# Eight-core hybrid encoder layer: POOL subtracts the rows of sums after the remainders of two more weight tiles

## The diff under test

POOL's loop over the weight tiles up to the attention called `differences(j)` straight after the lo of conv tile 4+j. Now it is called two tiles later: behind the lo of the fill and of the next tile of `UNITS` (for most stages the next conv tile, for stage 7 the tiles z0 and z1). What is computed, and on which engine, is the same. Both differences of a stage and the lo of the two tiles stay on POOL.

```diff
             for u in range(2, U_BACK):
                 if not lo_on_vector(u):
                     lo_of(u)
-                if UNITS[u][0] == "conv" and UNITS[u][1] >= X0:
-                    differences(UNITS[u][1] - X0)
+                for j in range(NX):
+                    if u == UNIT["conv", X0 + j] + 2:
+                        differences(j)
 
             pool.wait_ge(S["setup"], 3)
```

## The program it belongs to

```python
h = rms_norm(x, norm_mix_pre)
proj = h @ w_in                                    # q, k, v, z, xbc, dt
xbc = silu(depthwise_conv(xbc, conv_w, conv_b))    # width 5, centred
dt = softplus(dt_raw + dt_bias); a = -exp(a_log)
# one scan per direction, in chunks
a_cs  = cumsum(dt * a)                             # the sums, per head
seg   = a_cs[..., :, None] - a_cs[..., None, :]    # rows of sums minus columns
decay = exp(where(lower, seg, -inf))
y_diag = einsum(C B^T, decay, x * dt)
states = einsum(B, decay_states, x * dt)           # passed on from chunk to chunk
y = y_diag + y_off + x * d_skip
y = rms_norm(y * silu(z))
...
mix = concatenate([attn, y]) @ w_out               # attn: neighbourhood attention
x = x + rms_norm(mix)
x = x + rms_norm((gelu(conv(h2 @ w_gate)) * (h2 @ w_up)) @ w_down)
```

## Baseline

| | |
|---|---|
| median of 3 runs | 660.11 us (659.16 to 660.35) |
| profiled execution, time | 660.21 us |
| profiled execution, span of the slowest core (core 3) | 658.2 us (all cores 650.1 to 658.2) |
| PE busy | 597.4 us (91%) |
| DVE busy | 511.4 us (78%) |
| ACT busy | 291.3 us (44%) |
| POOL busy | 228.0 us (35%) |
| POOL, `differences`: eight of 86x1032 | 15.6 us, idle before them 137.1 us, until the DMA |

### One profiled run, no edit

One profiled execution on the slowest core, in us unless ns is written; L12 is line 12 of the kernel. 1 busy time (PEld: TensorE's weight loads), 2 busy tenths in 40 slices (PEclk: granted clock), 3 DMA queues, 4 the chain that ended last, 5 costly groups with the idle time before them and its releaser, 6 DMA issues.

```text
span 658.2 us, 10278 instructions; the slowest of 8 cores (650.1 to 658.2 us)
## 1 busy us (share of the span) xinstructions
PE 597.4 (91%) x3996; PEld 546.6 (83%) x3996; DVE 511.4 (78%) x824; ACT 291.3 (44%) x509; POOL 228.0 (35%) x126
## 2 busy tenths in 40 slices
PE   1489989999999999999699998979899999999994
PEld 0179888989999989999696778978799999999983
DVE  0895786489568797797978677767888888988885
ACT  3533336443244342433536576656444343334433
POOL 2551333440404303123265230001455555555551
PEclk9998989999999999999998777998999999999998
DMA  8600122411222221221336204671355566556641
GB/s 234 193 1 0 65 65 72 111 55 48 72 54 68 70 59 42 55 66 53 101 97 170 57 14 160 179 207 65 127 176 178 192 192 190 173 179 168 184 133 64
DMA packets 29024, 72.24 MB, mean 110 GB/s; under 512 B 2544, under 2 KB 13616, under 8 KB 28976
## 3 DMA queue, kind: packets, MB, share of 16 engines
q1 hardware_dynamic: 25868, 69.45, 35.6%
q10 hardware_dynamic: 3108, 2.13, 1.2%
HBM read 70.49 MB, written 1.08 MB: 109 GB/s over the span
## 4 chain that ended last, share of the span: by engine, by line
PE 44%; DVE 35%; issue 8%; ACT 8%; DMA 4%; POOL 0%; SPq 0%; ACTq 0%; DVEq 0%
PE bank L517 10%; PE bank L519 10%; PE bank L518 10%; DVE working L1672 6%; DVE normalised_rounded L1276 5%; DVE working L1301 4%; DVE working_rounded L1680 3%; ACT normalised_rounded L952 3%; DVE working L1673 2%; DMA weights<-w_proj 2%; DVE inputs L1288 2%; DMA inputs<-x 2%; DVE working L1674 2%; PE bank L670 2%; ACT working_rounded L1246 1%
## 5 line engine op out<-in xcount | busy, mean ns | idle before, releaser
L517 PE MATMUL bank<-normalised_rounded,weights_rounded 128*128 128x344 f32 (+4 forms) x480 | 157.2, 328 | 6.1 <-DVE weights_rounded L1276 3.4
L519 PE MATMUL bank<-normalised_rounded,weights_rounded 128*128 128x344 f32 (+4 forms) x480 | 153.3, 319 | 0.0
L518 PE MATMUL bank<-normalised_rounded,weights_rounded 128*128 128x344 f32 (+4 forms) x480 | 153.3, 319 | 0.0
L1709 POOL TENSOR_TENSOR normalised_rounded<-normalised,normalised_rounded 128x1024 fp32r<-128x1024 f32 x41 | 98.7, 2408 | 156.1 <-ACT normalised_rounded L952 156.1
L1301 DVE SCALAR_TENSOR_TENSOR working<-working 128x684 f32<-128x684 f32 (+2 forms) x88 | 91.0, 1034 | 15.4 <-ACT working L1021 13.1
L517 PEld LDWEIGHTS bank<-normalised_rounded,weights_rounded 128*128 128x128 f32 x480 | 91.9, 191 | 10.4 <-issue 4.6
L517 PE MATMUL bank<-inputs_rounded,normalised_rounded 128*128 128x258 f32 (+1 forms) x336 | 97.1, 289 | 2.0 <-POOL normalised_rounded L1709 2.0
L952 ACT CAST normalised_rounded<-normalised 128x1024 fp32r<-128x1024 f32 (+1 forms) x82 | 81.8, 1001 | 32.9 <-PE bank L519 32.4
L519 PE MATMUL bank<-inputs_rounded,normalised_rounded 128*128 128x258 f32 (+1 forms) x336 | 94.6, 281 | 0.0
L518 PE MATMUL bank<-inputs_rounded,normalised_rounded 128*128 128x258 f32 (+1 forms) x336 | 94.3, 281 | 0.0
L518 PEld LDWEIGHTS bank<-normalised_rounded,weights_rounded 128*128 128x128 f32 x480 | 91.9, 191 | 2.8
(11 more groups left out here) (229 smaller groups left out, 1167.4 us busy)
## 6 DMA issues: line engine op xcount, KB each, us to landing
normalised<-w_gu SPq DMA_DIRECT2D x44, 512.0 KB, 4.4
weights<-w_proj SPq DMA_DIRECT2D x32, 512.0 KB, 3.7
normalised<-w_down_rows SPq DMA_DIRECT2D x22, 512.0 KB, 3.6
normalised<-w_out_tiles SPq DMA_DIRECT2D x16, 384.0 KB, 4.0
inputs<-x SPq DMA_DIRECT2D x6, 688.0 KB, 12.6
working<-sums_by_head ACTq DMA_DIRECT2D x6, 346.7 KB
working<-bias SPq DMA_DIRECT2D x8, 192.0 KB, 3.0
working<-bias SPq DMA_DIRECT2D x8, 144.0 KB, 2.3
```

The source lines that it names most:

```text
L517: mm(out, hi_w, hi, start=first, stop=False)
L518: mm(out, hi_w, lo, start=False, stop=False)
L519: return mm(out, lo_w, hi, start=False, stop=last)
L1709: tt(unit_lo(u), unit_raw(u), unit_hi(u).bitcast(F), ALU.subtract).then_inc(S["lo_pool"], 1)
```

## A guess before measuring

PE was taken to set the time in the scan's stages, except behind stage 7, where it waits for DVE. The sum was 660.1 - 4.1 = 656.0 us, taken as 656.2 us, range 654.6 to 658.6 us.

## Timing with the edit

Change in run time: -0.87%.

In four executions each the kernel went from 659.73 us (659.16 to 660.35) to 654.70 us (654.49 to 655.16): ratio 0.9913, 95% interval 0.989 to 0.9937. Run again beside the last experiment it took 656.05 us where the kernel before took 659.91 us: ratio 0.9946, interval 0.9925 to 0.9968. So the change brings 0.5% to 0.9%, by these two ratios 3.6 to 5.7 us of 660. Executions in which the cores of one die were disturbed are left out of all medians, means and ratios here.

What follows compares the result with a forecast made beforehand.

Steps and rivals of the forecast that it cites:

- The collision: DVE's four conv taps beside POOL's two remainders: 7.91 us instead of 3.80 us, an excess of 4.1 us from mutual hold-up.
- The place: Behind stage 7 PE waits 5.0 us for DVE; about 4 us of that go as DVE leaves its taps earlier.
- The remainders are hidden while POOL waits: In stage 7 the second remainder ends at about 301.1 us, ahead of the DMA at 303.60 us, so differences are not delayed.
- what the first remainder costs DVE is taken from DVE's idle time: In stage 7 the first early remainder's cost to DVE comes out of its 4.09 us idle before the others' states.
- the strongest way to slower: Earlier remainders slow DVE's silu and weighting, costing PE some 0.3 us in each of seven stages, stage 7 waits staying: 662 us.
- The stages before gain nothing, as there PE is the limit.: In the scan's stages before 7 PE sets the time and hardly waits, so the change gains nothing there.

Runs made afterwards that it cites:

- the last experiment: Against the kernel before, only the differences of stages 4 to 7 moved two tiles later, those of 0 to 3 left; 656.47 us, ratio 0.9956.

## Afterwards

### Why the prediction was right on the collision and low on the gain

- **The collision.** The prediction read the 7.91 us of DVE's four taps, 3.8 us where POOL is idle, as DVE and POOL holding each other up, with POOL's two remainders of weight tiles (4.69 us) in just those microseconds. Shown: after the change the taps take 3.83 us, in stages 1 to 7 and on all cores. With POOL made to do 4.96 us of other subtractions there and the remainders still early, the taps took 5.63 us and the time was 657.71 us.
- **The place.** The prediction gave the gain to stage 7 alone, behind which PE waited 5.0 us for DVE. Right for the main part: moving the differences of stage 7 alone brought the mean core from 653.3 to 650.0 us, as much as the whole change (649.8 and 650.0 us). This is the main cause: the time between PE's states of tiles 6 and 7 fell from 26.92 to 22.90 us on the core that was slowest before, and to 22.9 us on every core; the mean over the cores of the profiled executions fell by 26.4 - 22.9 = 3.5 us. It followed the taps: after the change, with one of the two remainders left behind the differences, with POOL kept busy beside the taps, and before the change, 3.83, 4.81, 5.63 and 7.91 us of taps stood beside 22.90, 23.81, 24.66 and 26.92 us. Before the change that held to 0.1 us on five of the eight cores; on three it was 0.4 to 1.5 us longer than the taps explain, and there TensorE's granted clock had fallen in that stretch (0.87 to 0.94).
- **The remainders are hidden while POOL waits.** The differences were not delayed, as forecast. They came earlier, at 300.29 instead of 303.60 us (2.5 us earlier if measured from the states of tile 6), since DVE's shorter taps in stage 6 let ScalarE ask for the rows of sums at 286.41 instead of 291.19 us. That what the first remainder costs DVE is taken from DVE's idle time held in stage 7, where the addition in `masses` took 2.90 us instead of 0.68 us and 4.08 us of idle time were still left. It failed in stage 4: there the remainder holds up `y_of` and with it the `silu` that comes ahead of DVE's idle time, and PE waits 1.5 us for it, on all cores. The prediction had named this as the strongest way to slower, at some 0.3 us a stage.
- **"The stages before gain nothing, as there PE is the limit."** This step failed in both directions. The loss is the larger: on the mean of the cores the time from the states of tile 2 to those of tile 3 rose from 23.5 to 24.9 us with the wait just named. In stages 4 to 6, the three behind it, the taps became 2.8 to 5.0 us shorter, but from states to states they gained only 0.3 us together, as DVE had its idle time there and PE did set the time. The old collisions cost something on a few cores: in the kernel before, one core of eight waited 0.9 us for the `silu` of stage 6, and with stage 7 alone moved two did, with taps of 9.25 and 9.11 us. With the full change no core has such a stage.
- **The size.** Forecast was 656.2 us, a gain of 3.9 us; the first comparison, of four executions each, gave 654.70 us, 5.0 us less than before, and by its ratio 0.9913 of 660.1 us, 654.4 us. The step that failed is the rest of the sum: it took 4.1 us in stage 7, read on one core, and put everything else at nothing. On the slowest cores of the two profiled executions stage 7 gave 4.0 us as forecast. Beside it stood 0.7 us from stages 4 to 6, 1.5 us that the slowest core was earlier at the states of tile 0, 0.1 us behind stage 7 and 1.4 us lost in new waits, together 0.9 us more. Why the slowest core was earlier at tile 0 no run here settles. By executions (34 of the kernel before) the mean core gained 3.5 us, and the slowest of the eight, 4.6 us above the mean before, lay 2.9 us above it after, 1.7 us more.
- **What was luck.** In a second comparison, five later executions against 13 of the kernel before, the changed kernel took 656.05 us, 3.9 us less than before by the medians and 3.6 us by the ratio, as forecast. But the mean core gained only 3.1 us there, and the slowest lay 4.1 us above it; the 1.4 us lost in new waits were not in the sum, and what made up for them was not either. In single executions of the full change the slowest core lay 2.4 to 5.7 us above the mean. So much of the 1.7 us of the first comparison, which has four executions, can be chance; how much stays open.

### What to carry to other kernels

Where POOL and DVE both read SBUF, place POOL's work in DVE's idle time: idle time of POOL ahead of a wait is worth filling only if the engine beside it is idle or has slack there. Look for a DVE instruction that takes a multiple of its usual duration without an idle row; the excess is what can be had, but only as far as another engine waits for it: here 3.5 us in stage 7 and 0.3 us in three other stages with as long a collision. Judge a kernel on eight cores by the mean core as well as by the slowest: here the two moved by 3.5 and 5.1 us in the first comparison, by 3.1 and 3.6 us in the second.

### What the runs showed of the hardware

A DVE instruction that met two POOL instructions back to back was held up by both: 4.93 us instead of 0.94 us, ending 0.75 us after the second. In the kernel before, that was so in stages 4 to 7 on all eight cores, with 0.7 us each time. It goes the other way too: a POOL remainder that began at 289.43 us, 0.26 us after DVE's `silu` (1.22 us long), took 3.23 us instead of 2.39 us.

Between the states of tiles 6 and 7, where PE waited for DVE, TensorE's granted clock was 0.87 to 0.94 on four of the eight cores before, and 1.00 on all eight in every kernel with the differences of stage 7 moved. Busy time by stretch of the slowest core before, then after (us, busy and count of each engine, granted clock, DMA):

```profile
300.00:320.00 20.00, 16.80 (x138) 16.59 (x137) 17.36 (x28) 7.76 (x12) 6.56 (x3) 1.00 0.29 86
320.00:360.00 40.00, 36.40 (x264) 31.01 (x263) 33.64 (x94) 21.26 (x55) 22.41 (x20) 0.96 0.40 115
...
300.00:320.00 20.00, 18.80 (x159) 18.52 (x158) 18.07 (x37) 9.99 (x16) 4.60 (x3) 1.00 0.30 104
320.00:360.00 40.00, 36.76 (x275) 30.25 (x275) 33.24 (x93) 21.03 (x58) 24.00 (x24) 1.00 0.42 118
```

On these two cores PE was busy for 16.80 of 20 us before the granted clock fell to a mean of 0.96 (part of the stretch at 1.2 GHz, the rest at 2.4 GHz), and for 18.80 us where it stayed at 1.00. The busy time alone does not decide it: core 0 of the kernel before was busy for 16.80 us too and stayed at 1.00 until 360 us, and core 2 of the kernel after for 18.80 us and fell to 0.96. Over the eight cores the time at 1.2 GHz between 300 and 360 us was 4.7 us on average before, 1.3 us after and 1.7 us with stage 7 alone moved. At half the speed, 3.4 us less of it are worth 1.7 us at most, by estimate; what the clock adds to the gain was not tried by itself.
